# One decoder layer on eight cores: the order of the mixer's and the second FFN's steps, the held splits and the top-k rounds

**Profile.** One profiled execution on the slowest core, in us unless ns is written; L12 is line 12 of the kernel. 1 busy time (PEld: TensorE's weight loads), 2 busy tenths in 40 slices (PEclk: granted clock), 3 DMA queues, 4 the chain that ended last, 5 costly groups with the idle time before them and its releaser, 6 DMA issues.

```text
span 752.2 us, 9854 instructions; the slowest of 8 cores (749.0 to 752.2 us)
## 1 busy us (share of the span) xinstructions
PE 730.9 (97%) x3943; PEld 547.9 (73%) x3943; DVE 346.0 (46%) x497; ACT 268.0 (36%) x372; POOL 107.3 (14%) x133
## 2 busy tenths in 40 slices
PE   8999999999999999999999999999999999889975
PEld 7788888888888888888887767787676776456543
DVE  4844343343343333334327769988657635321101
ACT  5632232232222222223233333747668625211002
POOL 2034222222222200000015000113012001100000
PEclk9999999999999999999999999999999999999999
DMA  8433322322322232232259744751934799999995
GB/s 237 155 112 93 112 85 85 111 85 86 110 86 80 101 97 97 87 105 74 97 185 322 225 163 136 227 169 36 318 122 141 211 317 312 310 347 303 343 342 160
DMA packets 36093, 127.55 MB, mean 170 GB/s; under 512 B 4224, under 2 KB 4544, under 8 KB 36048
## 3 DMA queue, kind: packets, MB, share of 16 engines
q1 hardware_dynamic: 35712, 126.80, 52.0%
q0 software_dynamic: 192, 0.11, 0.1%
q10 hardware_dynamic: 144, 0.02, 0.0%
HBM read 126.64 MB, written 0.26 MB: 169 GB/s over the span
## 4 chain that ended last, share of the span: by engine, by line
PE 87%; DMA 7%; DVE 3%; ACT 1%; issue 1%; SPq 0%; POOL 0%; DVEq 0%
PE bank L1345 21%; PE bank L1346 21%; PE bank L1347 21%; PE bank L1369 12%; DMA raw<-w 5%; DMA xT<-xT_in 2%; PE bank L1529 1%; PE bank L1453 1%; PE bank L1511 1%; PE bank L1552 1%; PE bank L1506 1%; PE bank L1358 1%; PE bank L1359 1%; PE bank L1360 1%; DVE yc L1012 1%
## 5 line engine op out<-in xcount | busy, mean ns | idle before, releaser
L1345 PE MATMUL bank<-aH,wH 128*128 128x512 f32 x520 | 209.0, 402 | 0.0
L1346 PE MATMUL bank<-aL,wH 128*128 128x512 f32 x520 | 206.1, 396 | 0.0
L1347 PE MATMUL bank<-aH,wL 128*128 128x512 f32 x520 | 206.1, 396 | 0.0
L977 DVE TENSOR_TENSOR wL<-raw,wH 128x1024 fp32r<-128x1024 f32 (+3 forms) x92 | 117.5, 1282 | 162.2 <-ACT wH L721 161.4
L1345 PEld LDWEIGHTS bank<-aH,wH 128*128 128x128 f32 x520 | 97.9, 188 | 27.6 <-issue 4.5
L1347 PEld LDWEIGHTS bank<-aH,wL 128*128 128x128 f32 x520 | 97.9, 188 | 23.8
L1346 PEld LDWEIGHTS bank<-aL,wH 128*128 128x128 f32 x520 | 98.0, 188 | 23.7 <-issue 0.7
L721 ACT ACTIVATE wH<-raw 128x1024 fp32r<-128x1024 f32 (+3 forms) x92 | 93.4, 1024 | 55.3 <-PE bank L1347 53.1
L1369 PE MATMUL bank<-raw,aS 128*64 128x256 f32 x704 | 82.9, 383 | 3.4 <-DMA raw<-w 3.3
L1369 PEld LDWEIGHTS bank<-raw,aS 128*64 128x64 f32 x704 | 48.8, 137 | 33.2 <-issue 9.0
L1346 PE MATMUL bank<-hL,wH 128*128 128x512 f32 x176 | 69.8, 396 | 0.0
(11 more groups left out here) (255 smaller groups left out, 715.5 us busy)
## 6 DMA issues: line engine op xcount, KB each, us to landing
raw<-w SPq DMA_DIRECT2D x219, 512.0 KB, 7.8
raw<-w SPq DMA_DIRECT2D x16, 448.0 KB, 3.1
xT<-xT_in SPq DMA_DIRECT2D x4, 512.0 KB, 9.5
raw<-w SPq DMA_DIRECT2D x4, 256.0 KB, 7.8
raw<-w SPq DMA_DIRECT2D x2, 444.0 KB, 3.0
raw<-w SPq DMA_DIRECT2D x1, 296.0 KB, 2.5
outT<-xsk SPq DMA_DIRECT2D x2, 128.0 KB, 1.8
convc<-convc POOLq DMA_DIRECT2D x1, 60.0 KB, 2.5
```

The lines of the kernel that those rows point to most:

```text
L977: V.tensor_tensor(wL[SPLIT_OF[p]][:, 0:WIDTH[p]], raw[SLOT_OF[p]][:, 0:WIDTH[p]], wH[SPLIT_OF[p]][:, 0:WIDTH[p]].bitcast(F32), ALU.subtrac ...
L1345: mm(out, h, rh(b), start=first and b == 0, stop=False)
L1346: mm(out, h, rl_(b), start=False, stop=False)
L1347: ins = mm(out, l, rh(b), start=False, stop=last and b == blocks - 1)
```

**Old kernel.**

| | before |
|---|---|
| median of 3 runs (lowest to highest) | 754.0 us (753.5 to 755.28) |
| profiled execution: its time; span of its slowest core | 754.09 us; 752.2 us (cores 749.0 to 752.2) |
| TensorE (PE) busy | 730.9 us, 97% |
| VectorE (DVE) busy | 346.0 us, 46% |
| ScalarE (ACT) busy | 268.0 us, 36% |
| GpSimd (POOL) busy | 107.3 us, 14% |
| read from HBM | 126.64 MB, 169 GB/s over the span |
| weight loads | 219 of 512.0 KB, 23 smaller |
| chain that ended last | PE 87%, DMA 7%, DVE 3% |

**Computes.**

```python
x = x + 0.5 * swiglu(rms_norm(x), ffn1_w_gate, ffn1_w_up, ffn1_w_down)      # D 1024, D_FF 2816
p = rms_norm(x) @ w_in            # z, x/B/C, dt, q, k, v, q_idx, k_idx, w_idx, g_ssm, g_att
# A: chunked state-space scan: causal conv on x/B/C, 32 heads in 4 groups, gated group RMSNorm
y_ssm = mamba2_branch(z, xbc, dt, ...)
# B: indexer scores, the best 128 keys of each query, attention over those keys, 16 heads
y_att = dsa_branch(q, k, v, q_idx, k_idx, w_idx)
x = x + (sigmoid(g_ssm) * (y_ssm @ w_branch_ssm) + sigmoid(g_att) * (y_att @ w_branch_attn)) @ w_out
x = x + 0.5 * swiglu(rms_norm(x), ffn2_w_gate, ffn2_w_up, ffn2_w_down)
out = rms_norm(x)                 # 512 tokens, float32
```

**Modification.** Only lists are changed; every step does the same work. The panels lie in HBM in the order of the list, so the loads follow the new order too. Among the moves: key.1 and cs go from before C.0 to after x.0; logit.0 goes from after x.7 to before it; att.0.1 and att.1.0 stand before pv.3 and not behind it; att.3.0, att.2.1 and att.3.1 stand before x.13 and not behind it; x.13, x.14 and x.15 follow each other with nothing between; ssm.0.1 and xtr.12 stand behind x.15; the conv of block x.15 is placed at ssm.0.0, right behind x.15, and not at ssm.2.1 behind gss.2.

```diff
@@ -72,7 +72,7 @@
 OWN_UNITS = ["qi", "q0", "q1", "z0", "z1", "ga0", "z2", "ga1", "z3", "gs0", "gs1"]
 
 
-ROUNDS = [0, 0, 3, 3, 2, 2, 3, 1, 1, 0, 1, 0, 0, 0, 0, 0, 0, 0, 0, 0, 0, 0, 0, 0]
+ROUNDS = [0, 0, 3, 1, 2, 1, 3, 1, 2, 2, 1, 0, 0, 0, 0, 0, 0, 0, 0, 0, 0, 0, 0, 0]
 MIX = [s for g in range(G) for s in [("B", g), ("C", g)] + [("x", 4 * g + j) for j in range(4)]]
 CONVS = [s for s in MIX if s[0] != "C"]
 
@@ -89,39 +89,40 @@
 
 
 MIXER_ON = """
-tok.0 tok.1 rt.1 sum.1 tok.2 tok.3 own.qi.0 own.qi.1 own.qi.2 own.qi.3 ki.0 own.q0.0 own.q0.1 own.q0.2 own.q0.3
-B.0 key.0 turn.qi own.q1.0 own.q1.1 own.q1.2 own.q1.3 cs wi score.0 turn.q0
-C.0 key.1 score.1 score.2 score.3 score.4 score.5 score.6 score.7
-x.0
+tok.0 tok.1 rt.1 sum.1 tok.2 tok.3 own.qi.0 own.qi.1 own.qi.2 own.qi.3 ki.0
+B.0 turn.qi key.0 wi score.0 own.q0.0 own.q0.1 own.q0.2 own.q0.3
+C.0 score.1 score.2 score.3 score.4 own.q1.0 own.q1.1 own.q1.2 own.q1.3 score.5 score.6 score.7
+x.0 key.1 cs
 x.1
-x.2 own.z0.0 own.z0.1 own.z0.2 own.z0.3 turn.q1 btr.0 xtr.0
-x.3 own.ga0.0 own.ga0.1 own.ga0.2 own.ga0.3 xtr.1
-B.1 csq.0 xtr.2 turn.z0 xtr.3 own.z1.0 own.z1.1 own.z1.2 own.z1.3
-C.1 cb.0 state.0
-x.4
-x.5 y.0 cb.1 xtr.4 turn.z1
-x.6 csq.1 gss.0
-x.7 logit.0 logit.1 btr.1
-B.2 xtr.5 xtr.6 own.z2.0 own.z2.1 own.z2.2 own.z2.3 ptr.0 xtr.7 own.z3.0 own.z3.1 own.z3.2 own.z3.3 turn.z2
-C.2 own.ga1.0 own.ga1.1 own.ga1.2 own.ga1.3 logit.2
-x.8 ptr.1 logit.3 state.1 pv.0 y.1
-x.9 logit.4 ptr.2 ptr.3 xtr.8
-x.10 xtr.9 csq.2 own.gs0.0 own.gs0.1 own.gs0.2 own.gs0.3 pv.1 logit.5 cb.2 ptr.4
-x.11 logit.6 btr.2 ptr.5 gss.1 logit.7 own.gs1.0 own.gs1.1 own.gs1.2 own.gs1.3
-B.3 pv.2 ptr.6 xtr.10 att.0.0 xtr.11 ptr.7
-C.3 turn.z3 pv.3 att.0.1 att.1.0 att.2.0 att.1.1
-x.12 state.2
-x.13 att.3.0 xtr.12 y.2 btr.3 att.2.1 att.3.1
-x.14 csq.3 ssm.0.1
-x.15 ssm.1.1 xtr.13 ssm.0.0 gss.2 ssm.2.1 xtr.14 cb.3 ssm.1.0 ssm.2.0 ssm.3.0 xtr.15 ssm.4.0 state.3 ssm.3.1 y.3 gss.3
-ssm.5.0 ssm.6.0 ssm.7.0 sturn.0 ssm.4.1 ssm.5.1 ssm.6.1 ssm.7.1 out.0.0 out.1.0 sturn.1 out.0.1 out.1.1 out.2.1
-out.2.0 out.3.0 oturn.0 out.3.1 oturn.1 up2.0.0 up2.0.1 up2.1.0 rt.2 up2.0.2 up2.0.3 up2.1.1 up2.1.2 up2.1.3 up2.2.0
-up2.2.1 up2.3.0 up2.2.2 up2.2.3 uturn.0 uturn.1 up2.3.1 up2.4.0 down2.0.1 down2.0.0 uturn.2 down2.1.1 up2.3.2 up2.4.1
-down2.2.1 up2.4.2 up2.3.3 up2.4.3 up2.5.0 up2.5.1 up2.6.0 uturn.3 down2.1.0 up2.5.2 uturn.4 down2.3.1 down2.2.0
-up2.5.3 down2.3.0 up2.7.0 uturn.5 down2.4.1 up2.6.1 up2.6.2 down2.5.1 up2.6.3 up2.7.1 up2.8.0 up2.8.1 up2.7.2 uturn.6
-up2.7.3 up2.8.2 down2.4.0 uturn.7 up2.9.0 down2.5.0 up2.8.3 up2.9.1 up2.10.0 up2.9.2 up2.10.1 down2.6.1 up2.10.2
-down2.6.0 uturn.8 down2.7.0 up2.9.3 up2.10.3 uturn.9 down2.8.0 down2.9.0 down2.7.1 uturn.10 down2.8.1 down2.10.0
-down2.9.1 dturn.0 down2.10.1 dturn.1 sum.3
+x.2 turn.q0 btr.0 xtr.0
+x.3 xtr.1 own.ga0.0 own.ga0.1 own.ga0.2 own.ga0.3 cb.0 own.z0.0 own.z0.1 own.z0.2 own.z0.3 csq.0 turn.z0 xtr.2
+B.1
+C.1 xtr.3
+x.4 own.z1.0 own.z1.1 own.z1.2 own.z1.3 btr.1
+x.5 state.0 turn.q1
+x.6 turn.z1 logit.0 csq.1 own.z2.0 own.z2.1 own.z2.2 own.z2.3 y.0 turn.z2 xtr.4
+x.7 gss.0 ptr.0 cb.1 logit.1 own.z3.0 own.z3.1 own.z3.2 own.z3.3 own.ga1.0 own.ga1.1 own.ga1.2 own.ga1.3 xtr.5
+B.2 xtr.6 logit.2 ptr.1 xtr.7
+C.2 pv.0 logit.3 state.1 csq.2 logit.4 y.1 ptr.2
+x.8 ptr.3 logit.5
+x.9
+x.10 own.gs0.0 own.gs0.1 own.gs0.2 own.gs0.3 own.gs1.0 own.gs1.1 own.gs1.2 own.gs1.3 pv.1 turn.z3 xtr.8 att.0.0 ptr.4
+btr.2 cb.2 gss.1
+x.11 logit.6 logit.7 ptr.5 att.0.1 pv.2
+B.3 ptr.6 ptr.7 xtr.9
+C.3 att.1.0 pv.3 att.2.0 xtr.10 xtr.11
+x.12 csq.3 state.2 att.3.0 att.1.1 y.2 att.2.1 btr.3 att.3.1
+x.13
+x.14
+x.15 ssm.0.0 xtr.12 ssm.1.0 gss.2 xtr.13 xtr.14 ssm.2.0 xtr.15 ssm.0.1 cb.3 ssm.3.0 state.3 y.3 ssm.1.1 ssm.4.0
+ssm.2.1 gss.3 ssm.3.1 ssm.4.1 ssm.5.0 ssm.6.0 ssm.5.1 ssm.7.0 ssm.6.1 sturn.0 ssm.7.1 sturn.1 out.0.1 out.0.0 out.1.0
+out.1.1 out.2.0 out.2.1 out.3.0 out.3.1 oturn.0 oturn.1 up2.0.0 up2.1.0 up2.0.1 rt.2 up2.1.1 up2.0.2 up2.1.2 up2.0.3
+up2.2.0 up2.1.3 uturn.0 up2.3.0 uturn.1 up2.2.1 down2.0.0 up2.3.1 up2.2.2 up2.2.3 up2.3.2 up2.3.3 uturn.2 down2.0.1
+down2.1.1 up2.5.0 up2.4.0 up2.4.1 up2.4.2 up2.5.1 up2.4.3 up2.5.2 down2.1.0 down2.2.0 uturn.3 up2.5.3 uturn.4 uturn.5
+down2.3.0 down2.2.1 up2.7.0 up2.7.1 down2.4.0 down2.3.1 up2.6.0 up2.6.1 up2.6.2 up2.6.3 uturn.6 down2.5.0 up2.7.2
+up2.7.3 up2.8.0 down2.4.1 up2.8.1 down2.6.0 down2.5.1 down2.6.1 up2.9.0 up2.9.1 up2.9.2 up2.8.2 up2.8.3 up2.10.0
+uturn.7 up2.9.3 up2.10.1 uturn.8 up2.10.2 down2.7.1 up2.10.3 uturn.9 down2.8.1 down2.7.0 down2.8.0 down2.9.0 uturn.10
+down2.10.0 down2.9.1 dturn.0 down2.10.1 dturn.1 sum.3
 """
 
 STEPS = [("up1", 0), ("up1", 1), ("up1", 2), ("sum", 0)] + [("up1", j) for j in range(3, 2 * KF)]
@@ -132,15 +133,15 @@
 OWN_STEPS = {"own", "up2"} | WIDE
 
 HOLD = set(steps_of("""
...
 """))
 
 
@@ -306,7 +307,7 @@
     if _p:
         CONV_OF[_p[0]] = _i
 
-LAST_CONV, LAST_SILU = steps_of("ssm.2.1 ssm.2.0")
+LAST_CONV, LAST_SILU = steps_of("ssm.0.0 ssm.2.0")
 
 
 class Chain:
```

More of the change, by code:

```diff
@@ L134 @@
 HOLD = set(steps_of("""
[L135 to L143, removed]
+B.0 B.1 C.3 att.0.0 att.1.1 att.2.0 att.3.0 att.3.1 btr.0 btr.2 csq.0 csq.1 csq.2 down2.10.0 down2.2.1 down2.4.1
+down2.5.0 down2.7.0 down2.7.1 down2.8.1 down2.9.0 gss.1 key.1 ki.0 logit.0 logit.1 logit.6 logit.7 oturn.0 out.2.0
+out.2.1 own.ga0.1 own.ga0.2 own.ga1.0 own.ga1.2 own.gs0.2 own.gs1.2 own.q0.0 own.q1.0 own.q1.1 own.q1.2 own.q1.3
+own.qi.0 own.qi.1 own.qi.3 own.z0.1 own.z0.3 own.z1.0 own.z1.3 own.z2.0 own.z2.1 ptr.0 ptr.1 ptr.2 ptr.5 ptr.7 pv.0
+score.1 score.2 score.3 score.4 score.5 score.6 score.7 ssm.1.1 ssm.2.0 ssm.2.1 ssm.3.0 ssm.4.1 ssm.5.0 ssm.6.1
+ssm.7.1 state.0 state.3 sturn.0 sum.1 sum.3 turn.z0 turn.z3 up2.0.0 up2.0.2 up2.0.3 up2.1.3 up2.10.1 up2.10.2 up2.2.0
+up2.2.1 up2.2.2 up2.2.3 up2.3.0 up2.3.1 up2.3.2 up2.4.1 up2.4.3 up2.5.1 up2.5.2 up2.7.2 up2.7.3 up2.8.0 up2.8.1
+up2.9.3 uturn.10 uturn.2 uturn.3 uturn.5 uturn.7 uturn.9 x.1 x.10 x.13 x.3 x.5 x.6 x.7 x.8 x.9 xtr.10 xtr.11 xtr.12
+xtr.13 xtr.15 xtr.2 xtr.3 xtr.5 xtr.6 xtr.7 xtr.8 xtr.9 y.2 y.3
 """))
```

**Effect.** About level: a run takes 0.18% less time than it did.

| | before | changed |
|---|---|---|
| median of 22 runs (lowest to highest) | 754.08 us (753.5 to 756.31) | 753.12 us (751.47 to 755.29) |
| ratio of the two | | 0.9982, 95% interval 0.9975 to 0.9989 |
| the same pair once more, on the chip called chip 5 below | 754.04 us | 752.77 us (752.5 of the 10 of 12 runs that the ratio uses), ratio 0.9971 (0.9956 to 0.9987) |
| profiled execution; span of its slowest core | 754.09 us; 752.2 us | 755.29 us; 753.4 us |
| spans of the eight cores | 749.0 to 752.2 us | 745.9 to 753.4 us |

The change makes the kernel faster by 0.18%, or 1.4 us by the ratio (0.0018 x 754.08). The profiled execution of the changed kernel is its slowest of the 22, so its traces are read for where the time lies, core by core, and not for the total.

What follows compares the result with a forecast made beforehand. TensorE was taken to bound the kernel up to about 600 us, then the weight stream. Earlier x.15 and the shorter ring cancel, half the 1.7 us gap may go: about -0.8 us, 753.2 us, range 748.5 to 757.5.

Steps and rivals of the forecast that it cites:

- What bounds the kernel: Up to about 600 us TensorE bounds the kernel; from there to the last landing the weight stream does.
- x.15 ends 1.6 us earlier: At the end of x.15: with ssm.0.1 and xtr.12 moved behind it, it ends 1.01 + 0.59 = 1.6 us earlier.
- TensorE has hardly a hole: Before 600 us TensorE has hardly any idle time, so the new order can only keep it full.
- The ring reaches one panel less far, and the two cancel: At x.15's end one 512 KB panel fewer is loaded, costing 1.7 to 1.8 us, which cancels the 1.6 us gain.
- May take half of the 1.7 us gap: Attention panels used earlier fill idle DMA time and may take half the 1.7 us stream gap at 635 to 640 us.
- The conv of x.15 comes out from behind gss.2 and closes holes of TensorE: Behind x.15: the moved conv should close TensorE holes such as the 1.5 us at 645 to 650 us.
- such holes lie under a busy stream: TensorE holes like the 1.5 us at 645 to 650 us lie under busy loads and do not move the last landing.
- The tail: The steps behind the last weight panel keep their order.
- The slower case: VectorE delivers late, TensorE stops 4 us before x.15, all later loads shift equally: 758 us; slower by over 0.2%: 0.27.

**Why the prediction came out as it did.**

**The measured outcome and its cause.** 753.12 us against 754.08, a ratio of 0.9982 (0.9975 to 0.9989); the forecast was 753.2 us, taken as no change that can be told, with -0.8 us. The cause of the gain is in the mixer's new order, its held splits and its top-k rounds, which were changed together: TensorE needs 245.8 us and not 250.2 us from the first token matmul to the end of x.15, the mixer's last window block, on every core, and the last panel of the weight stream lands at a median of 738.5 us and not 742.2. With the mixer's new order alone the kernel had the whole ratio (0.9970 beside 0.9971 of the full change on the same chip); with the second FFN's new order alone, on another chip, it had none (1.0009, 0.9996 to 1.0023). Which of the mixer's lists carries it was not separated.

**What bounds the kernel: right for the kernel before.** TensorE was said to bound it up to 600 us and the stream from there. In the profile of the changed kernel, taken in its slowest run, the second half holds only for some cores. On cores 3, 4, 6 and 7 the clock fell to half twice (10.2 us near 637 us, 6.8 us near 681 us), and TensorE set the end, 12 us or more behind the last landing, against under 9 us on the others.

**"x.15 ends 1.6 us earlier": the step that was wrong in size.** The forecast counted the two steps that move behind block x.15, an ssm panel and a transpose, and took the order of the rest for free. Measured are 4.4 us; the 1.6 us of the two steps are no gain in themselves, as TensorE does them behind x.15 now. The trace adds up by line (distances from one matmul's start to the next, core 5, before and changed): panels multiplied as they are 48.69 and 46.71 us with one panel fewer; transposes xtr 6.07 and 5.15 us with one fewer; the three passes of the split panels 132.70 and 131.33 us with the same 552 matmuls; scores 5.01 and 4.47 us with the same 16; the state products 7.20 and 7.92 us, which got dearer; the rest -0.3. So beside the steps that moved (1.01 us for the panel, about 0.5 us for the transpose), a wait of 0.6 us for a normalised attention row near 527 us went away, and some 2.3 us are in the distances between the same matmuls. Which neighbour a step has seems to decide that; it is read from the distances on core 5 and was not tried by a run of its own. A split panel that follows another one takes a median of 5.62 us in the new order and one that follows something else 5.71 us (6 and 17 panels); in the old order it is 5.67 and 5.79 us (4 and 19). Two panels of the old order stood right behind the state products and took 6.02 and 6.10 us; none does in the new one. The forecast's "TensorE has hardly a hole" was read from busy shares of 1.00, and those hide such gaps: the trace shows no idle time in a panel of 5.69 us or in one of 6.10 us of the same 24 matmuls.

**"The ring reaches one panel less far, and the two cancel": wrong.** The forecast held that the loads lose by the later ssm panel what the earlier end of x.15 gives. At the end of x.15 the stream had landed a median of 156.5 panels before and 155.95 changed (in panels of 512 KB from 4 KB packets, the smaller pieces at the start left out). That is 0.55 of a panel, 0.9 to 1.0 us at the forecast's own 1.7 to 1.8 us a panel, and not one. 4.15 us sooner at x.15 (632.95 to 628.8) less that gives about 3.2 us; the last landing came 3.7 us sooner. The two don't cancel: the landing follows x.15. It came 107.6 to 109.9 us behind it on the cores of the kernel before and 109.0 to 110.1 us on those of the changed one. And where TensorE came late to x.15 for another reason the landing came late with it: in the profiles of two kernels with the new mixer (the second FFN as before; the SiLU first) cores 2 and 3 had a granted clock of 0.81 from 402 to 563 us and ended x.15 at 650.4 to 651.7 us, some 22 us later than the changed kernel, and their last landing came 110.4 to 112.2 us behind that.

**"May take half of the 1.7 us gap": wrong.** The forecast let attention panels that are used earlier fill half of the one gap in the stream. The gap is no smaller. On core 6 it stood at 635 to 640 us with a share of 0.66 (1.7 us lost); now shares of 0.86 and 0.61 at 625 to 630 and 630 to 635 us lose 0.7 + 1.95 us. It only lies earlier.

**"The conv of x.15 comes out from behind gss.2 and closes holes of TensorE": right for the hole it names, but a larger one opened.** The kernel before has a wait of 1.87 us for squares of group 3, which ends 16.5 us behind the end of x.15 on every core and is the hole the forecast saw at 645 to 650 us; it is gone. On core 0, where neither kernel has half clock there, TensorE's waits from x.15 to the second FFN add up to 5.98 us before and 5.41 us changed. But while the conv moved, ScalarE kept the SiLU of x.15 behind the root of gss.2, with a table load of 1.28 us before each, and so xtr.15, the transpose of that block, came 8.33 us behind x.15 where it came 8.25 us before. Fewer panels stood in between (three and not six), so TensorE idled for 3.13 us, and on seven of eight cores the granted clock then fell to half for 3.4 to 10.2 us. Filling the hole with 2.5 us of matmuls that nothing reads kept the clock at 1.00 there on all cores and gave 37.0 us from x.15 to the second FFN; putting the SiLU ahead of the root closed the hole to 0.54 us and gave 36.0 us.

That stretch takes a median of 40.5 us in the changed kernel and 36.8 us in the one before. 3.8 us of the 4.15 us that TensorE was ahead are gone by its end, but not all are lost: on core 0 it is 37.05 and 36.36 us, that is 0.7 us more with 1.6 us more work, the two steps that moved. The other 3.1 us are half clock (40.5 - 37.05 changed, less 36.8 - 36.36 before). That is the slowest of 22 runs; in a profile on another chip the stretch takes 38.6 us, and half clock costs some 1.1 us by the same sum. The forecast said too that such holes lie under a busy stream and don't move the last landing. That held for the landing (a median of 739.1 us in the changed kernel and with the SiLU first) but not for the end of the cores with the longest half clock.

The Trainium skill, page "ScalarE: Activation LUTs", section "What ACT_TABLE_LOAD costs", puts such a load at about 1283 ns for every set. The trace agrees, with 1.28 us for each. The Trainium skill, page "TensorE: Matmul & The Clock Gate", section "Terms", takes the cost of a throttled time as that time by one minus the granted share. By that, 10.2 us at 0.50 cost an estimated 5.1 us; the trace shows less, 4.5 us: 41.59 us from x.15 to the second FFN on core 6, with 10.2 us of half clock, against 37.05 us on core 0 with none.

**The tail: right.** The forecast let the steps behind the last panel take what they took. Where the stream sets the end, the end still lies under 9 us behind the last landing, before (752.2 - 743.4 = 8.8 us on core 6) and changed (748.2 - 739.3 = 8.9 us on core 0).

**The sum.** -0.8 us was near the measured -1.0 of the medians and -1.4 of the ratio by luck: it was half of a gap that did not shrink. A gain of 3.7 us in the stream was missed, and so was the half clock behind x.15 that takes back most of it on the slowest core. The slower case, a late transpose or split ahead of x.15, did not come: TensorE's waits there were 0.8 us before and 0.2 us changed.

**What to carry to other kernels.**

Where a stream of loads sets the end and its slots fall free at one point of the compute, what counts is when TensorE reaches that point; take the time between two matmuls from the timeline there, since a busy share of 1.00 didn't show what a change of neighbour costs, here from a tenth of a microsecond to 0.4 us a panel. When a step is moved off one engine's chain, check that the next engine on it gets it in time too: here the conv moved and its SiLU did not. Here an idle time of TensorE of 3.13 us cost more than itself, as half clock followed; 2.5 us of matmuls that nothing reads held the clock and made the stretch no longer (37.0 us). When steps are moved across the point at which a stretch is cut, take their own time out before two stretches are compared.

**What the runs showed of the hardware that was not expected.**

The same list of matmuls from the first token matmul to the end of x.15 took the same time to 0.1 us on all eight cores of each profile of the kernel before, of the changed one on both chips, and of the variants on chip 5 (250.2 or 245.8 us). But the half clock after one and the same hole of 3.13 us differs from core to core: none at that place on core 0, 3.4 us on core 2, 6.8 us on cores 1 and 5, 10.2 us on cores 3, 4, 6 and 7 in one execution. That alone spreads the stretch to up2.0.0 from 37.0 to 41.6 us, and a time taken from the slowest core of eight collects the worst of it. Why the cores differ was not tried.

A shorter hole was followed by half clock too. The kernel before, and the one with the second FFN's new order alone, have a hole of 1.87 us that ends 16.5 us behind x.15; on 7 of their 16 cores the clock fell to half 0.6 to 1.4 us after it, for 3.4 us and once for 10.2 us. No run filled that hole, so here the cause is read from its place alone; the changed kernel has neither that hole nor a fall of the clock at that place.
